# A reordered opening and finer issue orders in a hybrid state-space layer: u ahead of the x tiles, block 1's within-chunk products ahead of the gate, sample and states ahead of the pool maps

### What is the reference?

```python
def _layer(x, ...):
    h = _rmsnorm(x, norm_mix_g)
    proj = h @ w_in                                  # (2048, 1024) @ (1024, 1024)
    u, v = proj[..., :D_S5], proj[..., D_S5:]        # 512 and 512 channels
    y_s5, new_re, new_im = _s5_mixer(u, ...)         # scan of 32 groups x 64 complex states,
                                                     # y = gelu(Re(C h) + D u); y = y * sigmoid(y @ w_glu)
    y_pool, new_pool = _pool_mixer(v, ...)           # means over trailing windows 2/4/8/16 minus v,
                                                     # a 128x128 map per group, a scale per channel
    x = x + jnp.concatenate([y_s5, y_pool], axis=-1) @ w_out
    h = _rmsnorm(x, norm_ffn_g)
    y_ffn, new_conv = _conv_ffn(h, ...)              # (gelu(conv3(h @ w_up_gate)) * conv3(h @ w_up_val)) @ w_down, d_ff 2816
    return x + y_ffn, ...

y_prompt = _rmsnorm(xp, norm_final_g)                # and the same layer for one token of each of 128 samples
```

### What does the change do?

No computation is added or taken away; the orders of the lists change.

- Transfers: u of block 1 is stored and loaded again ahead of the loads of x tiles 12 to 15, not behind them. The first half of `w_out` is issued as soon as u of block 0 is back, and the second half only once y of block 0 is back.
- Opening on ScalarE: the four copies of u of block 1 come ahead of the copy of `T8m`; a one-element GELU stands ahead of block 1's last transposes; the pool copies of block 0 come right behind `gelu_y(0)`; the sample's normalization moves behind the first copy of block 2's v.
- Opening on TensorE: two of block 0's pool maps come ahead of `from_states(0)` and the last two transposes of block 2 behind `chunk_states(1)`; in block 1 the v half of block 2's projection comes ahead of the u half (and `nth_in` counts accordingly), and `within_chunks(1)` ahead of `gate_proj(0)`.
- Later blocks: `chunk_states(b + 1)` and the sample's products come ahead of `pool_map(b)`, and block 3's pool maps are split, two ahead of and two behind the first up-projection.
- On GpSimd the second `halo` comes ahead of the second half of `w_out`, and the sample's `inv1` stays behind that half.

```diff
@@ -293,5 +293,7 @@
 
+    nth_in = lambda b, m: (m + 4) % 8 if b == 2 else m
+
     def turns_in(b, ms):
         for m in ms:
-            turn(("i", b, m), s_iev, 8 * b + m + 1)
+            turn(("i", b, m), s_iev, 8 * b + nth_in(b, m) + 1)
 
@@ -317,7 +319,8 @@
     turns_in(1, range(8))
-    turns_tr1(2, range(4))
+    turns_tr1(2, (0, 1))
     turns_four("pm", 0, s_pev)
+    turns_tr1(2, (2, 3))
     for b in range(1, NBLK):
         if b < last:
-            turns_in(b + 1, range(4))
+            turns_in(b + 1, range(4, 8) if b == 1 else range(4))
         turns_four("gl", b - 1, s_mix)
@@ -326,3 +329,3 @@
         if b < last:
-            turns_in(b + 1, range(4, 8))
+            turns_in(b + 1, range(4) if b == 1 else range(4, 8))
         if b == 2:
@@ -343,3 +346,2 @@
         turns_op(b - 1, (3,))
-        turns_four("pm", b, s_pev)
         if b == 1:
@@ -349,2 +351,3 @@
             turn(("op", "s"), s_xas, 1, 2)
+        turns_four("pm", b, s_pev)
     turns_tr2(last - 1)
@@ -401,3 +404,3 @@
         def u_out(b):
-            e.wait_ge(s_iev, 8 * b + 4)
+            e.wait_ge(s_iev, 8 * b + (8 if b == 2 else 4))
             dst = um_d[b].rearrange("(j h) (x f) -> j x h f", j=T8, x=8)
@@ -454,6 +457,6 @@
             e.dma_start(out=T8s[:, j, :, :].rearrange("p g h -> p (g h)"), in_=kd_d[16 * (7 - j):16 * (7 - j) + 128, :]).then_inc(s_t8, 16)
-        for n in range(12, 16):
-            x1_load(n)
         u_out(1)
         u_in(1)
+        for n in range(12, 16):
+            x1_load(n)
         y_out(0)
@@ -640,6 +643,6 @@
 
-        def pool_map(b):
+        def pool_map(b, gs=range(4)):
             e.wait_ge(s_poolw, 16)
             e.wait_ge(s_pld, 4 * b + 4)
-            for g in range(4):
+            for g in gs:
                 take(("pm", b, g))
@@ -717,6 +720,5 @@
         norm1_tr(2, 1)
+        pool_map(0, (0, 1))
         from_states(0)
-        norm1_tr(2, 2)
-        norm1_tr(2, 3)
-        pool_map(0)
+        pool_map(0, (2, 3))
 
@@ -724,7 +726,14 @@
 
-            chunk_states(b)
+            if b == 1:
+                chunk_states(b)
+            if b == 1:
+                norm1_tr(2, 2)
+                norm1_tr(2, 3)
             if b < last:
-                in_proj(b + 1, range(4))
+                in_proj(b + 1, range(4, 8) if b == 1 else range(4))
+            if b == 1:
+                within_chunks(b)
             gate_proj(b - 1)
-            within_chunks(b)
+            if b > 1:
+                within_chunks(b)
             if b == last:
@@ -732,3 +741,3 @@
             if b < last:
-                in_proj(b + 1, range(4, 8))
+                in_proj(b + 1, range(4) if b == 1 else range(4, 8))
             if b == 2:
@@ -779,3 +788,2 @@
                 from_states(b)
-            pool_map(b)
             if b == 1:
@@ -795,2 +803,6 @@
                 ins.then_inc(s_spm)
+            if b < last:
+                chunk_states(b + 1)
+            if b < last:
+                pool_map(b)
             if b == 3:
@@ -829,2 +841,3 @@
 
+        pool_map(last, (0, 1))
         e.wait_ge(s_yg, 4 * NBLK)
@@ -832,2 +845,3 @@
         up(0, (0,))
+        pool_map(last, (2, 3))
         norm2_tr(last - 1, range(4))
@@ -909,3 +923,3 @@
             for m in ms:
-                e.wait_ge(s_i, 8 * b + m + 1)
+                e.wait_ge(s_i, 8 * b + nth_in(b, m) + 1)
                 if b > 0 and m == 0:
@@ -923,3 +937,3 @@
 
-        def evac_pool(b):
+        def evac_pool(b, gs=range(4)):
             e.wait_ge(s_ps2, 1)
@@ -1055,2 +1069,3 @@
         normed1(7)
+        e.activation(out=thS[:, 0, 0:1], in_=stat[:, 63:64], func=AF.Gelu)
         evac_tr1(1, 2)
@@ -1059,5 +1074,5 @@
             square1(n)
+        evac_in(1, range(4))
         e.wait_ge(s_t8, 16 * T8)
         e.activation(out=T8m[:, 0::2], in_=T8s[:, :, 0::2, :].rearrange("p j g h -> p g j h"), func=AF.Copy).then_inc(s_t8a)
-        evac_in(1, range(4))
         normed1(8)
@@ -1070,7 +1085,6 @@
         gelu_y(0)
+        evac_pool(0)
         evac_tr1(2, 2)
         evac_tr1(2, 3)
-        evac_pool(0)
         square1(SAMP1)
-        normed1(SAMP1)
 
@@ -1078,6 +1092,10 @@
         for b in range(1, NBLK):
-            if b + 2 <= last:
+            if b == 1:
+                evac_in(2, (4,))
+                normed1(SAMP1)
                 square1(n3)
+                evac_in(2, (5,))
                 square1(n3 + 1)
-            if b < last:
+                evac_in(2, (6, 7))
+            elif b < last:
                 evac_in(b + 1, range(4))
@@ -1098,3 +1116,3 @@
             if b < last:
-                evac_in(b + 1, range(4, 8))
+                evac_in(b + 1, range(4) if b == 1 else range(4, 8))
             if b == 2:
@@ -1143,3 +1161,3 @@
                 square2(b - 1, 3)
-                evac_pool(b)
+                evac_pool(b, (0, 1))
                 normed2(b - 1, 3)
@@ -1167,2 +1185,3 @@
         scale_wup(1, 0)
+        evac_pool(last, (2, 3))
         tap2(0, (0,))
@@ -1436,4 +1455,2 @@
                 e.tensor_copy(out=Hb[:, :, :, 0], in_=HL[:]).then_inc(o.up(s_v))
-            if b == 1:
-                gated(0)
             if b == 3:
@@ -1444,2 +1461,4 @@
             T3(out=D1, in0=A1, in1=tabs[:], op=ALU.mult).then_inc(o.up(s_v))
+            if b == 1:
+                gated(0)
             if b == 3:
@@ -1507,8 +1526,2 @@
                 xadd(b - 1, 3)
-                pool_less(b + 1)
-            if b == 3:
-
-                e.wait_ge(s_xs2, 16)
-                e.wait_ge(s_sop, 1)
-                STT(out=xs2[0:NS, :], in0=rb2(("op", "s"))[0:NS, :], scalar=0.5, in1=xs2[0:NS, :], op0=ALU.mult, op1=ALU.add).then_inc(o.up(s_xas))
             if b == 1:
@@ -1521,2 +1534,9 @@
                    in1=ps2.unsqueeze(2).broadcast_to([128, 4, NS]), op=ALU.mult).then_inc(o.up(s_smp))
+            if b < last:
+                pool_less(b + 1)
+            if b == 3:
+
+                e.wait_ge(s_xs2, 16)
+                e.wait_ge(s_sop, 1)
+                STT(out=xs2[0:NS, :], in0=rb2(("op", "s"))[0:NS, :], scalar=0.5, in1=xs2[0:NS, :], op0=ALU.mult, op1=ALU.add).then_inc(o.up(s_xas))
         taps(0)
@@ -1632,6 +1652,7 @@
 
-        for n in range(8, 12, 2):
-            inv1(n, 2)
         e.wait_ge(s_kmm, 1)
+        e.wait_ge(s_u8, 16)
         e.dma_start(out=w_out[:, 0:4, :], in_=k3(w_out_d)[:, 0:4, :]).then_inc(s_wout, 16)
+        for n in range(8, 12, 2):
+            inv1(n, 2)
 
@@ -1640,4 +1661,6 @@
         halo(1)
+        halo(2)
         e.wait_ge(s_t8m, 1)
         e.wait_ge(s_t8a, 1)
+        e.wait_ge(s_ygu, 16)
         e.dma_start(out=w_out[:, 4:8, :], in_=k3(w_out_d)[:, 4:8, :]).then_inc(s_wout, 16)
@@ -1645,3 +1668,3 @@
         for b in range(1, NBLK):
-            if b < last:
+            if 1 < b < last:
                 halo(b + 1)
```

More of the change, by code:

```diff
@@ L454, in _ @@
             e.dma_start(out=T8s[:, j, :, :].rearrange("p g h -> p (g h)"), in_=kd_d[16 * (7 - j):16 * (7 - j) + 128, :]).then_inc(s_t8, 16)
+        u_out(1)
+        u_in(1)
         for n in range(12, 16):
             x1_load(n)
-        u_out(1)
-        u_in(1)
         y_out(0)
@@ L1631, in inv2 @@
             inv_rms(17 + 4 * b + t, 128, s_sq2, 4 * b + t + 1, s_ra2, s_rs2)
+        e.wait_ge(s_kmm, 1)
+        e.wait_ge(s_u8, 16)
+        e.dma_start(out=w_out[:, 0:4, :], in_=k3(w_out_d)[:, 0:4, :]).then_inc(s_wout, 16)
         for n in range(8, 12, 2):
             inv1(n, 2)
-        e.wait_ge(s_kmm, 1)
-        e.dma_start(out=w_out[:, 0:4, :], in_=k3(w_out_d)[:, 0:4, :]).then_inc(s_wout, 16)
         e.wait_ge(s_t8, 16 * T8)
```

### What does the profiler show before the change?

The page is one execution under the profiler, slowest core; times in us unless marked ns, Lnnn a source line. Parts: engine busy times, 40 slices in busy tenths (PEclk is TensorE's granted clock), DMA queues, the critical chain, the costliest instruction groups (busy, mean ns, idle before and its releaser), DMA issues.

```text
span 730.7 us, 12304 instructions; the slowest of 8 cores (723.6 to 730.7 us)
## 1 busy us (share of the span) xinstructions
PE 654.6 (90%) x4464; PEld 317.2 (43%) x4464; DVE 475.3 (65%) x459; ACT 403.7 (55%) x613; POOL 186.9 (26%) x181
## 2 busy tenths in 40 slices
PE   0576658999888999999999999999999999999995
PEld 0343425555443444444444444444444444444442
DVE  6999849688891656677777777777777732243222
ACT  5996575664766856876767666676754111111111
POOL 2542310100220043444343432323233110000000
PEclk9987969999997999999999999999999999999998
DMA  8946846394883252755543532212100633234311
GB/s 242 340 94 176 148 132 194 113 261 153 185 252 114 94 178 72 173 127 113 119 116 89 123 94 70 86 60 87 58 1 0 209 126 107 90 116 148 115 58 57
DMA packets 38410, 92.99 MB, mean 127 GB/s; under 512 B 5456, under 2 KB 15552, under 8 KB 38320
## 3 DMA queue, kind: packets, MB, share of 16 engines
q1 hardware_dynamic: 32064, 80.52, 35.2%
q0 software_dynamic: 6288, 11.70, 9.1%
HBM read 78.60 MB, written 22.96 MB: 139 GB/s over the span
## 4 chain that ended last, share of the span: by engine, by line
PE 83%; DMA 6%; SPq 3%; ACT 3%; issue 2%; DVE 2%; POOL 0%; ACTq 0%; DVEq 0%; POOLq 0%
PE ps L825 42%; PE ps L874 21%; PE ps L666 5%; PE ps L593 5%; DMA um<-sb_uJ 2%; DMA sb_stg<-w_in 2%; PE ps L683 2%; PE ps L654 2%; SPq L405 2%; PE ps L572 1%; PE ps L802 1%; ACT sb_hT L906 1%; PE ps L608 1%; DMA sb_yg<-ym 1%; PE ps L827 1%
## 5 line engine op out<-in xcount | busy, mean ns | idle before, releaser
L825 PE MATMUL ps<-sb_h,sb_w_up 128*128 128x512 bf16 x1400 | 312.8, 378 | 0.2 <-ACT sb_h L996 0.2
L1387 DVE SCALAR_TENSOR_TENSOR sb_cvt<-ps,sb_vecs,sb_cvt 128x1023 f32<-128x1023 f32 (+1 forms) x88 | 112.8, 1282 | 84.9 <-ACT sb_cvt L1157 84.9
L825 PEld LDWEIGHTS ps<-sb_h,sb_w_up 128*128 128x128 bf16 x1400 | 112.1, 97 | 125.3 <-issue 1.3
L1157 ACT ACTIVATE sb_cvt<-ps,sb_vecs 128x1024 f32<-128x1024 f32 (+1 forms) x88 | 105.5, 1201 | 98.2 <-PE ps L827 52.5
L1674 POOL TENSOR_TENSOR sb_actT<-sb_cvt 128x1024 bf16<-128x1024 f32 (+1 forms) x44 | 103.6, 2356 | 193.6 <-DVE sb_cvt L1389 193.6
L874 PE MATMUL ps<-sb_w_dn,sb_actT 128*128 128x512 bf16 x704 | 152.3, 379 | 0.0
L1389 DVE SCALAR_TENSOR_TENSOR sb_cvt<-ps,sb_vecs,sb_cvt 128x1022 f32<-128x1022 f32 x88 | 112.8, 1282 | 9.2
L874 PEld LDWEIGHTS ps<-sb_w_dn,sb_actT 128*128 128x128 bf16 x704 | 68.7, 98 | 83.2 <-issue 0.4
L1587 POOL TENSOR_SCALAR sb_stae<-sb_stat 128x1 f32<-128x1 f32 (+2 forms) x43 | 16.6, 387 | 295.9 <-ACT sb_yo L1210 136.0
L1210 ACT ACTIVATE sb_yo<-sb_xd 128x1024 f32<-128x1024 f32 (+1 forms) x17 | 18.0, 1057 | 123.4 <-DVE sb_xd L1573 123.4
L983 ACT ACTIVATE sb_w_up<-sb_wsd,sb_vecs 128x256 bf16<-128x256 f32 x152 | 64.2, 497 | 0.3 <-DMA sb_wsd<-w_up 0.3
(11 more groups left out here) (229 smaller groups left out, 599.1 us busy)
## 6 DMA issues: line engine op xcount, KB each, us to landing
sb_wsd<-w_up SPq DMA_DIRECT2D x38, 512.0 KB, 3.9
sb_x<-x SPq DMA_DIRECT2D x22, 512.0 KB, 7.3
x<-sb_x SPq DMA_DIRECT2D x16, 512.0 KB, 5.3
sb_xd<-x SPq DMA_DIRECT2D x16, 512.0 KB, 4.3
y<-sb_yo SPq DMA_DIRECT2D x16, 512.0 KB, 2.9
sb_w_dn<-w_down POOLq DMA_DIRECT2D x22, 256.0 KB, 4.9
sb_stg<-w_in SPq DMA_DIRECT2D x8, 512.0 KB, 12.9
sb_x1b<-x SPq DMA_DIRECT2D x6, 512.0 KB, 8.3
```

Source lines behind the costliest of these rows:

```text
L825: ins = e.matmul(o[:, i * 512:(i + 1) * 512], lhsT=w, rhs=h2[2 * u + i][:, k, 0:512], start=(k == 0), stop=(k == 7))
L1157: e.activation(out=cvt[:, n % 2, gv, 0:1024 - c0], in_=bank(2 * pair(h), 2)[:, c0:1024], func=AF.Identity, scale=cw(ch, 2), bias=cb(ch)).t ...
L1387: STT(out=c1, in0=p1, scalar=cw(ch, 1), in1=c1, op0=ALU.mult, op1=ALU.add).then_inc(o.up(s_v))
```

### What were the times without the change?

| | before |
|---|---|
| time, median of 3 runs | 736.26 us (735.14 to 736.79) |
| profiled execution, its own time | 731.69 us |
| its span on the slowest core (core 4) | 730.7 us |
| spans of the 8 cores | 723.6 to 730.7 us |
| TensorE busy | 654.6 us (90%) |
| VectorE busy | 475.3 us (65%) |
| ScalarE busy | 403.7 us (55%) |
| TensorE busy from 60 to 100 us | 23.76 us of 40, granted clock 0.84 |
| TensorE busy from 200 to 240 us | 33.84 us of 40, granted clock 0.87 |
| TensorE busy from 340 to 560 us | 220.00 us of 220, granted clock 1.00 |

### What was predicted before the run?

Where the change acts, TensorE was taken to wait for memory round trips and other engines' late copies, not its own work. Opening 9 us plus end 4 us gave 13 us less: 723 us, range 717 to 730.

### Did it help?

The edit saved 1.5% of the run time.

| | before | after |
|---|---|---|
| time, median of 4 runs each | 735.7 us | 724.71 us (722.06 to 726.72) |
| ratio after to before | | 0.9853, 95% interval 0.9822 to 0.9883 |
| profiled execution: span of the slowest core | 730.7 us (core 4) | 723.5 us (core 1) |
| median span, cores 0 to 3 and 4 to 7 | 727.5 and 727.6 us | 719.3 and 717.5 us |

The kernel is 11.0 us (1.5%) faster, inside the range forecast and 1.7 us above the 723 us forecast. Lines are of the slowest core of each profiled execution, core 4 before and core 1 after; where the cores differ much, the median of the eight is given too.

The account below looks back on a forecast made before the run.

Parts of the forecast that it names:

- 9 us in the opening: Opening: block 1's chunk inputs start about 10.5 us earlier, less 1.5 us for a ScalarE stand, leaving 9 us.
- u ahead of the x tiles lets its stores land by 82 us: Opening, block 1's u: stores land by about 82 us, u back by about 86, chunk inputs at about 90, not 100.69.
- its copies a little earlier: Opening: block 1's u copied slightly earlier, helping its stores land by about 82 us; no separate size given.
- 1.5 us off for ScalarE's stand, which leaves 9 us for the gate and the output projection to inherit: Opening: ScalarE waits before the sample's normalization, costing 1.5 of 10.5 us; block 1's gate and output projection inherit 9 us.
- 4 us at the end: End of blocks: sample's output projection no longer waits for pool-map copies, 4.7 us less about 0.7 for remaining pool maps.
- The strongest rival, 740 us because y comes back no earlier: Opening: ScalarE stands until about 111 us, block 2's gate and u half slip some 4 us; 740 us; slower given 0.04.

### Why the prediction held in its sum, and where its steps were off

**The main cause, outright.** The 11.0 us (735.7 to 724.71) are two gains of nearly equal size. At the end of the mixer's blocks, the sample's output projection no longer stands behind the pool maps: that part alone, put into the kernel before, took 0.9915 of its time (0.9879 to 0.9951), 6.3 us. In the opening, two parts work as one: the loads of w_out leave the stretch in which block 1's u makes its round trip through memory, and ScalarE copies u ahead of T8m, so that it does not first wait for the load of T8s, from which T8m is copied. These two, put into the kernel before with the sample's scale ahead of the new wait, took 0.9932 of its time (0.9901 to 0.9964), 5.0 us. The traces give the same split without a difference of times. The start of from_states in block 3, behind the opening and ahead of the end, comes at 216.6 us on the median core before and at 212.0 after: 4.6 us from the opening. From there to the sample's transposes behind the first up-projections it is 28.5 us before and 22.9 after: 5.6 us from the end.

**The size and the direction: right.** The forecast was 723 us, in a range of 717 to 730, from 9 us in the opening and 4 at the end. The sum came out near partly by luck, as two errors of the terms cancel in part: the opening gave some 5 us where 9 were forecast, the end some 6 where 4 were.

**Step "u ahead of the x tiles lets its stores land by 82 us": the time right, the cause mostly wrong.** The stores did land by 81.1 us (19.12 us from the first store to the load back before, 7.28 after), and the chunk inputs started at 88.55 us behind the GELU of block 0, where about 90 were forecast. The forecast named x tiles and w_out as what lay in the stores' way, and let the order of u and x and earlier copies do the work; the move of w_out has no part in its reasoning. With u ahead of x as the only change to the kernel before, the time was 1.0026 of it (0.9994 to 1.0058), and u still came back only at 93.8 us. With that order undone in the changed kernel, the first store to the load back took 7.86 us (7.9 to 9.7 on the eight cores, against 7.1 to 7.6), and the time was 0.9814 of the kernel before (0.9699 to 0.9929). What held the stores was w_out, 2.1 MB that GpSimd issued at 75 and 79 us in the kernel before: with u ahead of x alone, its queue had 61.9% of the transfer engines' time between 73 and 95 us, and the queue of u 10.4%. Put back there in the changed kernel, w_out stretched the round trip to 20.8 us and the time to 732.88 us. The Trainium skill, page "DMA: Bandwidth & Descriptors", section "Issuing engines are not separate DMA queues", says that transfers started by the scalar, sync or gpsimd engine run on the same 16 DMA engines and interleave whichever engine started them. These runs agree: the stores of u are in SyncE's queue and w_out is in GpSimd's, and moving w_out in the kernel before, with the order of x and u left as it was, took the round trip from 19.12 to 7.14 us.

**Step "its copies a little earlier": named in passing, but the opening's whole gain hangs on it.** The stores of u do not start earlier than before (73.3 us on the median core in both kernels); the order of the copies keeps them from starting later. Moving w_out alone left the time at 0.9994 of the kernel before (0.9958 to 1.0031). The first half of w_out is then issued beside the load of T8s, which takes 9.4 us to land (3.0 before). ScalarE stands 5.51 us for it (1.86 before), and the old order copies u behind it, so that the stores start at 81.6 us. With u copied ahead as well they start at 75.8 us, and the 5.0 us are there. With that one step taken away, the changed kernel took 729.16 us, 0.9916 of the kernel before (0.9887 to 0.9945), about what the end alone gives.

**Step "1.5 us off for ScalarE's stand, which leaves 9 us for the gate and the output projection to inherit": mis-sized.** The stand was seen, in the right place, but it lasted 8.48 us (2.8 to 8.7 on the eight cores). The scale of the sample's normalization stood on GpSimd behind the return of y and the issue of w_out's second half, and then took 4.6 us, from 100.1 to 104.7. The lead of block 1's chunk inputs, 12.1 us by the slowest cores of the two traces (8.5 on the median core), had shrunk to 5.1 (2.6 on the median core) at the second half of block 2's projection, v in the kernel before and u in the changed one (117.38 to 112.31 us). With the scale ahead of that wait the stand was gone, and the way from one place to the other took 18.06 us instead of 23.76 (18.0 to 19.5 us on the eight cores, against 20.2 to 24.2). The start of block 3's from_states then came at 209.4 us on the median core instead of 212.0. What this is worth in the kernel's time stays open: 0.9791 of the kernel before (0.9686 to 0.9896), against 0.9853 for the change, with intervals that overlap.

**Step "4 us at the end": too small by about 2, and put together otherwise.** The 4.7 us from the end of from_states to the projection were counted as waiting. TensorE stood for only 3.1 of them; in the other 1.6 it ran the four pool maps, and those the changed kernel runs as well, two behind the projection and two behind the first up-projection, 0.6 us each pair. Left out was that the projection itself would be shorter by 2.84 us: 6.42 us at a granted clock of 0.56, after six microseconds in which TensorE was busy for 2.73; 3.58 us at 1.00 in the changed kernel, where it follows from_states at once. In the four kernels that keep the old end it took 4.9 to 6.6 us on all 32 cores, in the six with the new end 3.6 us on 42 of 48 cores. What made the clock fall stays open: on the slowest core of the kernel before it was down, at 0.58, while the pool maps ran, ahead of the 3.1 us stand.

**The strongest rival, 740 us because y comes back no earlier: did not happen,** as y was loaded back at 94.64 us instead of 104.20. Its price was not tried. With w_out put back, y did come back late, at 109.61 us, and the time was 0.9968 of the kernel before (0.9944 to 0.9992); but there the sample's scale no longer waited for y, and ScalarE did not stand before the sample's normalization, which is where the rival had its loss.

**What stays open:** the other parts (pool maps ahead of from_states, products within chunks ahead of the gate, v half ahead of u half, chunk inputs ahead of the pool maps) were not run one by one. The gains of the end and of the two parts of the opening add up to 11.3 us, the measured whole, but that does not show the others to be worth nothing, as the run of the two parts had not ScalarE's 8.48 us stand. With the stand gone from the changed kernel too, block 3's from_states starts at 209.4 us on the median core, against 211.4 with the two parts alone: some 2 us may be theirs. One of them can be seen in the traces: in the kernel before a table load of 1.28 us on ScalarE comes between the landing of u's stores and the GELU of block 0; in the changed kernel it comes ahead of the one-element GELU, at 61.3 us, and block 0's GELU starts at 86.3 us with none before it.

### What carries over to other kernels?

When a small store is slow to land, ask which queue had the transfer engines' time in that stretch, not what stood ahead in its own queue: here a large load from another engine's queue cost the round trip some 8 to 12 us, and the neighbour in the list about 1. A load that is moved collides with something at its new place, so look at what waits for the transfers there and take that wait out of the path as well. Before pricing the removal of a wait of TensorE, take the work it does in that stretch out of the sum, as it stays, and read the granted clock of what follows: here a projection ran 2.84 us shorter at the higher clock. To see what each of two gains is worth, find a step that lies between them, and read its start on all cores.

### What did the runs show of the hardware that was not expected?

The issuing of the eight stores often took longer beside w_out, but not always, and it was not what delayed u. It took 4.9 to 5.4 us on the eight cores of the changed kernel, 6.3 to 9.6 in the kernel before, and 5.2 to 10.6 with w_out put back. With u ahead of x alone it took 5.15 us on the slowest core, and u still came back 20.0 us after the first store.

GpSimd's two instructions for the sample's scale (16x1) took 0.22 and 0.58 us in the kernel before, and 1.78 and 2.63 us in the changed one, where VectorE ran its scan from 99.55 to 104.3 us; the profile's times on GpSimd are rough, but ScalarE's normalization, which waits for the second, started only at 104.83 us. With the scale ahead of the wait, and so ahead of the scan, they took 0.22 and 0.57 us. In the kernel before, the like pair for two x tiles (128x2) took 1.84 and 2.77 us beside block 0's scan (70.3 to 75.0 us), and 0.22 and 0.72 at 107.9 us, with no scan running. No run moved the scan by itself.
